# A decoder step with paged sample attention: the value pages' low parts move from GpSimd and VectorE in turn to VectorE alone

## What was changed

GpSimd's loop over the even value pages is taken out. VectorE makes both lows of a step, the even page's ahead of the odd one's, at the place where it made the odd one's. Each low still counts up the semaphore of its parity, so the waits of TensorE, of the page loads and of ScalarE stay as they were.

```diff
@@ -617,18 +617,6 @@
-            def v_lows(b):
-                for n in range(0, NPG, 2):
-                    pool.wait_ge(v_high, b * NPG + (n + 1 - NPG))
-                    high, low = value_halves(n, is_number(b, DB))
-                    nc.gpsimd.tensor_tensor(low, vpage[:, n % 4, :], high.bitcast(F32), ALU.subtract
-                                            ).then_inc(v_low[0], 1)
-
-            with pool.Fori(1, DB) as b:
-                v_lows(b)
-            v_lows(DB)
@@ -1764,7 +1752,7 @@
             def value_low(b, n):
                 dve.wait_ge(v_high, b * NPG + (n + 1 - NPG))
                 high, low = value_halves(n, is_number(b, DB))
-                v.tensor_tensor(low, vpage[:, n % 4, :], high.bitcast(F32), ALU.subtract).then_inc(v_low[1], 1)
+                v.tensor_tensor(low, vpage[:, n % 4, :], high.bitcast(F32), ALU.subtract).then_inc(v_low[n % 2], 1)
@@ -1815,6 +1803,7 @@
                     if ahead and c == NCH:
                         key_low(b, NPG)
                     if values and c:
+                        value_low(b, 2 * c - 2)
                         value_low(b, 2 * c - 1)
```

## What the kernel has to compute

```python
def attend(q, kg, vg, valid):
    s = jnp.einsum('bqhd,bqkhd->bqhk', q, kg, preferred_element_type=jnp.float32) * (HEAD_DIM ** -0.5)
    s = jnp.where(valid[:, :, None, :], s, NEG)
    p = jax.nn.softmax(s, axis=-1).astype(vg.dtype)
    return jnp.einsum('bqhk,bqkhd->bqhd', p, vg)
...
    kg = jnp.where(in_past, cache_k[layer, phys, off], k[bi, nidx])
    vg = jnp.where(in_past, cache_v[layer, phys, off], v[bi, nidx])
    return attend(q, kg, vg, valid).reshape(B, T, ATTN_WIDTH)
```

## The kernel as it stood

| | before |
|---|---|
| median of 3 runs | 3489.48 us |
| lowest, highest | 3482.59, 3491.1 us |
| span of the profiled execution | 3484.2 us |
| TensorE busy | 3274.9 us, 94% |
| VectorE busy | 1454.4 us, 42% |
| ScalarE busy | 927.5 us, 27% |
| GpSimd busy | 1139.6 us, 33% |
| DMA | 387.11 MB, mean 111 GB/s |

### Profiler output for the unedited kernel

One profiled execution on the slowest core, in us unless ns is written; L12 is line 12 of the kernel. 1 busy time (PEld: TensorE's weight loads), 2 busy tenths in 40 slices (PEclk: granted clock), 3 DMA queues, 4 the chain that ended last, 5 costly groups with the idle time before them and its releaser, 6 DMA issues.

```text
span 3484.2 us, 56351 instructions
## 1 busy us (share of the span) xinstructions
PE 3274.9 (94%) x23141; PEld 3081.4 (88%) x23141; DVE 1454.4 (42%) x1705; ACT 927.5 (27%) x1051; POOL 1139.6 (33%) x355
## 2 busy tenths in 40 slices
PE   7999899998899998899899999999999999999998
PEld 6996599997777776699899999999999999999997
DVE  4554297886787886311321211222121212121115
ACT  4222121112565655322312121111212121211113
POOL 4333233331032333433433333333333333333331
PEclk8999999999999998899999999999999999999999
DMA  6222233332487786523222222222222232222221
GB/s 199 73 78 66 83 96 109 89 96 83 151 294 263 265 299 222 183 82 84 61 76 83 82 76 73 85 74 85 74 78 81 74 85 74 85 73 85 74 85 67
DMA packets 408454, 387.11 MB, mean 111 GB/s; under 512 B 11096, under 2 KB 346313, under 8 KB 406785
## 3 DMA queue, kind: packets, MB, share of 16 engines
q1 hardware_dynamic: 393925, 372.79, 34.5%
q10 hardware_dynamic: 12292, 7.33, 0.7%
q0 software_dynamic: 2048, 4.20, 0.4%
HBM read 367.13 MB, written 17.36 MB: 110 GB/s over the span
## 4 chain that ended last, share of the span: by engine, by line
PE 63%; issue 24%; POOL 7%; DVE 3%; DMA 1%; ACT 1%; POOLq 0%; SPq 0%; ACTq 0%; DVEq 0%
PE PS L1106 32%; PE PS L1127 16%; PE PS L663 12%; POOL vlow L626 4%; POOL wl L583 2%; DVE GL L1909 1%; POOL HL L590 1%; PE PS L731 1%; DMA raw<-in_w_in 0%; DMA vpage<-in_cache_v 0%; PE PS L804 0%; PE PS L791 0%; POOLq L612 0%; PE PS L1070 0%; PE PS L782 0%
## 5 line engine op out<-in xcount | busy, mean ns | idle before, releaser
L583 POOL TENSOR_TENSOR wl<-raw,wh 128x2048 fp32r<-128x2048 f32 x198 | 909.6, 4594 | 1774.9 <-ACT wh L1443 1153.6
L1106 PE MATMUL PS<-HH,wh 128*128 128x288 f32 x2816 | 606.1, 297 | 20.0 <-DVE XT L1916 14.8
L1443 ACT ACTIVATE wh<-raw 128x2048 fp32r<-128x2048 f32 x130 | 249.2, 1917 | 1399.5 <-PE PS L1106 899.5
L1106 PE MATMUL PS<-HL,wh 128*128 128x288 f32 x2816 | 604.3, 296 | 0.0
L1106 PE MATMUL PS<-HH,wl 128*128 128x288 f32 x2816 | 603.7, 296 | 0.0
L663 PE MATMUL PS<-HH,wh 128*128 128x288 f32 (+1 forms) x2112 | 463.2, 301 | 14.2 <-DVE HL L1538 4.4
L1106 PEld LDWEIGHTS PS<-HH,wh 128*128 128x128 f32 x2816 | 454.4, 189 | 24.6 <-DVE XT L1916 16.8
L1106 PEld LDWEIGHTS PS<-HH,wl 128*128 128x128 f32 x2816 | 455.0, 189 | 0.0
L1106 PEld LDWEIGHTS PS<-HL,wh 128*128 128x128 f32 x2816 | 454.8, 189 | 0.0
L663 PE MATMUL PS<-HL,wh 128*128 128x288 f32 (+1 forms) x2112 | 454.5, 297 | 0.0
L663 PE MATMUL PS<-HH,wl 128*128 128x288 f32 (+1 forms) x2112 | 454.4, 297 | 0.0
(11 more groups left out here) (210 smaller groups left out, 4034.7 us busy)
## 6 DMA issues: line engine op xcount, KB each, us to landing
kpage<-in_cache_k SPq DMA_DIRECT2D x128, 512.0 KB, 5.3
vpage<-in_cache_v SPq DMA_DIRECT2D x128, 512.0 KB, 4.8
raw<-in_w_in SPq DMA_DIRECT2D x50, 1024.0 KB, 5.4
raw<-in_w_gate SPq DMA_DIRECT2D x44, 1024.0 KB, 5.5
raw<-in_w_up SPq DMA_DIRECT2D x44, 1024.0 KB, 5.5
raw<-in_w_down SPq DMA_DIRECT2D x44, 1024.0 KB, 5.1
raw<-in_w_out SPq DMA_DIRECT2D x16, 1024.0 KB, 5.9
x_keep<-XT SPq DMA_DIRECT2D x1, 4608.0 KB, 16.2
```

The costliest lines, as they stand in the source:

```text
L583: nc.gpsimd.tensor_tensor(wl[:, parity, :], raw[:, parity, :], wh[:, parity, :].bitcast(F32), ALU.subtract).then_inc(low_ready, 1)
L1106: last = nc.tensor.matmul(pair(j)[:, n, :], w[:, parity, k * P:(k + 1) * P], h[:, k, n * HALF:(n + 1) * HALF], start=(k == 0 and w is wh a ...
L1443: nc.scalar.activation(wh[:, p, :], raw[:, p, :], ACT.Copy).then_inc(high_ready, 1)
```

## Timing with the edit

The edit hardly moved the run time (+0.44%).

The changed kernel took 3502.18 us (median of 4 runs, 3496.96 to 3506.51) against 3486.61 us before in the same set of runs: a ratio of 1.0044, 95% interval 1.0030 to 1.0058. It is slower by about 15.6 us.

What follows compares the result with a forecast made beforehand. It took VectorE, together with TensorE, to set the pace in the sample attention. Its terms, 3.5 us for starts and middles + 7.2 for tails - 2.2 gained, sum to 8.5 us; it predicted 3498 us (0.24% more), range 3487 to 3508.

Steps and rivals of the forecast that it cites:

- the tail of a sample pays in full, about 1.2 us, because the key low stands ahead of the value low: Sample's end: page 14 ready at about 1122.8, page 15 at 1124.0 against 1122.8; 1.2 us in six samples, 7.2 us.
- half a wait for GpSimd, so a pair costs about what one stalled low cost: Middle of a sample: VectorE's 2.28 us low is 1.22 us alone; a pair costs 2.4 us, almost nothing more.
- 0.5 us per sample at its start and middle: Pair costs 0.8 us more at the start, almost nothing mid-sample, some hidden behind TensorE; seven samples, 3.5 us.
- The strongest way to the other side: Without the stall loop, five middle steps gain up to 0.3 us each in seven samples, 10 us; about 3483 us; faster 0.06.
- the seventh turn gains 1.2 us and the last stretch 1 us: Seventh sample has no next key low; in the last stretch VectorE's other lows stall behind GpSimd; 2.2 us subtracted.

## Review

### Why the prediction was right in its direction and range, and where its sum was off

The prediction was 3498 us, +0.24%, within 3487 to 3508; the change measured 3502.18 us, +0.44%. The outcome that it held likeliest, a change within 0.3%, did not come; a larger slowdown had a chance of 0.40.

Here a turn is the time from one sample's sum of the output rows to the next one's, and a low is the low part of a page, one operation of VectorE or GpSimd. Turns are read from one profiled execution of each kernel.

**The main cause.** The change puts page 14's low, in the last step of each of six turns, behind the next sample's first key low on VectorE. TensorE then stands idle for 3.58 us in one piece, where it had stood idle for 1.79 and 0.60 us, and after it the granted clock falls from 2.4 to 1.2 GHz for some 13 us in every turn instead of every second one. With that one low alone moved to VectorE, the kernel took 3504.77 us (1.0048 of before, 1.0034 to 1.0063), and with all the others moved and that one left on GpSimd 3479.61 us (0.9984, 0.9970 to 0.9997).

**The wait and the clock, priced apart.** A turn went from 61.41 to 64.92 us, 3.5 us more. With TensorE kept busy during the wait by transposes that nothing reads, so that its clock stayed at 1.00, a turn took 60.64 us with the change and 59.20 us without it. So the clock costs 4.3 us a turn after (64.92 - 60.64) and 2.2 us before (61.41 - 59.20): 2.1 us of the 3.5 are clock, and 1.4 us (60.64 - 59.20) are the moved work itself. The Trainium skill, page "TensorE: Matmul & The Clock Gate", section "Part 1: The HAM clock gate (the "warmup" mystery)", says that a gate halves TensorE's clock after idleness and that activity lifts it again. On the fall the trace agrees, with 1.00 before the wait and 0.50 behind it; on the way back it shows TensorE busy for 13.00 of 13.00 us at 0.50 before the clock returned.

**The step "the tail of a sample pays in full, about 1.2 us, because the key low stands ahead of the value low": the mechanism held, the size did not.** The delay itself was as forecast: with the transposes in both kernels, from the maximum of the scores of step 7 (VectorE's TENSOR_REDUCE, the last before the tail) to the end of a turn it took 13.6 us with the change and 12.5 us without, 1.1 us more. What the step left out is that a wait of TensorE has a second price. The trace of the kernel before shows it: turns alternated between 60.4 to 60.8 us at a clock of 0.96 and 62.1 to 62.9 us at 0.93, while the prediction's rows are of one tail alone, behind which the clock stayed full. The prediction counted 7.2 us for six tails; with the clock they cost about 6 x (1.1 + 2.1) = 19 us.

**Luck in the range.** With 19 us for the tails and its other terms as they were, the prediction's own sum would have been 3.5 + 19 - 2.2 = 20 us, about 3510 us and outside its range. The measured time lies inside because the last two stretches gave back 6.4 us instead of 2.2, and the starts and middles cost about 2.4 us (0.4 in each of six turns) instead of 3.5. So corrected, the terms come to about 15 us; 15.6 were measured.

**The step "half a wait for GpSimd, so a pair costs about what one stalled low cost": right.** Alone, all 128 of VectorE's lows take 1.205 to 1.227 us; before, the median of VectorE's 64 was 2.31 us, and one ended 1.09 us behind the end of GpSimd's. A pair takes 2.34 us. The Trainium skill, page "SBUF — State Buffer", section "SBUF: two separate sides", says why: a VectorE operation with two inputs in SBUF and a GpSimd operation that reads SBUF take one port pair as an exclusive lock, and the one that comes second is blocked. The trace agrees: 2.31 us fell to 1.21, while VectorE's key lows, which have one of their two inputs in PSUM, took 1.20 to 1.23 us before too.

**The step "0.5 us per sample at its start and middle": about right.** With the transposes in both kernels, the maximum of step 2 comes at 17.2 us of a turn with the change and at 16.5 without, 0.7 us later (the prediction had 0.8 for the start), and that of step 7 at 47.1 and 46.7, 0.4 us later.

**The strongest way to the other side, that the stall loop paces the middle and each of five middle steps gains 0.3 us: a fifth of it happened.** With the transposes in both kernels, the maxima of steps 2 and 7 lie 30.2 us apart without the change and 29.9 with it: the five steps gained 0.3 us together, and not 0.3 each. The stalls were in VectorE's own time, and the second low filled nearly all of that time. (The terms of that way add up to about 3484 us, where the prediction wrote 3483.)

**The step "the seventh turn gains 1.2 us and the last stretch 1 us": right in sign, short in size.** The seventh turn, which fetches no next keys, gained 1.5 us (61.77 to 60.32). The last sample's values, where no keys are worked, took 48.4 us instead of 53.4, 4.9 us less. There GpSimd's first two lows took 5.66 us, VectorE's stalled beside them, and the page loads wait for the lows:

```profile
1380.53 5.66 POOL L626 TENSOR_TENSOR vlow<-vpage,vhigh 128x1024 fp32r<-128x1024 f32 x2 [13.31 <-ACT vhigh L1340]
1381.43 2.53 DVE L1767 TENSOR_TENSOR vlow<-vpage,vhigh 128x1024 fp32r<-128x1024 f32 x1 [1.33 <-ACT vhigh L1340]
...
1386.94 1.57 SPq L497 DMA_DIRECT2D vpage<-in_cache_v  x2
```

After, the four lows need 2.36 and 2.35 us, and the same pair of loads (pages 6 and 7) goes out 13.0 us into the stretch instead of 15.0:

```profile
1399.29 2.36 DVE L1755 TENSOR_TENSOR vlow<-vpage,vhigh 128x1024 fp32r<-128x1024 f32 x2 [0.39 <-ACT vhigh L1328]
...
1402.03 2.35 DVE L1755 TENSOR_TENSOR vlow<-vpage,vhigh 128x1024 fp32r<-128x1024 f32 x2
...
1404.30 1.45 SPq L497 DMA_DIRECT2D vpage<-in_cache_v  x2
```

With the last sample's even lows left on GpSimd the stretch stayed at 53.6 us, so the gain comes with moving them; that the earlier loads carry it is read from the trace and was not tried by itself.

**What stays open.** Why the clock falls behind one wait and not behind another is not settled. Before, turns with the same waits of 1.78 or 1.79 and 0.60 or 0.61 us end with and without a fall. These are the waits of a turn that ends with one:

```profile
1180.17 0.50 PE L1002 MATMUL PS<-vhigh,pt 128*128 128x512 f32 x1 [1.78 <-POOL vlow L626]
...
1181.97 0.79 PE L1002 MATMUL PS<-vhigh,pt 128*128 128x512 f32 x1 [0.61 <-DVE vlow L1767]
```

With page 14's low made ahead of the key low, the waits were 0.61 and then 1.78 us, the same sum, and the clock fell in all five turns; that kernel took 3490.25 us (1.0009 of before, 0.9997 to 1.0020), no better than before. And in the kernel before with 13 transposes in each tail, whose five turns kept a clock of 1.00, it fell in the turn after them behind a single wait of 1.0 us; with the change and 24 transposes, a wait of 1.0 us at the same place had no fall behind it. The same page and section of the Trainium skill says that what the gate looks at runs on its own time and doesn't start with the kernel. That would fit the same waits having a fall behind them and not; no run here tested it.

### What to carry to other kernels

Before work moves to another engine, list what that engine does in order at each place, the ends of loops above all: here seven of eight moved operations in a turn filled, but for some 0.4 us, time that had been lost to a stall, and the eighth landed behind one that had to wait for its input. Price a wait of TensorE twice, as time and as clock, and compare the granted clock of several turns rather than of one. Where a wait can't be removed, some three microseconds of work that nothing reads, in each of six turns, gave back 0.8% here (3502.18 to 3473.77 us), and a shorter filler (13 transposes instead of 24) sped up the kernel before as well, to 0.9964 of its time.

### What the runs showed of the hardware

- Behind waits of TensorE of 1.78 and 0.61 us, with the products of one page between them, its clock was halved at the end of every second turn; with transposes in the first of them (0.38 and 0.59 us of waiting left) it stayed full in all five turns. The half clock lasted some 13 us although TensorE was busy all the while (14.00 us busy of 14.00, at a granted clock of 0.51).
- One such fall cost 4.3 us (64.92 less 60.64) and not the half of 13 us. A likely reason, not tried by itself: at full clock TensorE has waits in the same place (14.85 us busy of 16.00), as VectorE and ScalarE share the turn's pace.
